# An MLP up projection with stationary weights, high and low token parts side by side, in a two-layer decoder trunk

**Profiler page.** The page is one execution under the profiler, slowest core; times in us unless marked ns, Lnnn a source line. Parts: engine busy times, 40 slices in busy tenths (PEclk is TensorE's granted clock), DMA queues, the critical chain, the costliest instruction groups (busy, mean ns, idle before and its releaser), DMA issues.

```text
span 2898.1 us, 32455 instructions
## 1 busy us (share of the span) xinstructions
PE 2866.7 (99%) x13098; PEld 2366.9 (82%) x13098; DVE 1695.5 (59%) x1720; ACT 1431.5 (49%) x1871; POOL 182.3 (6%) x205
## 2 busy tenths in 40 slices
PE   7999999999999999999999999999999999999999
PEld 6878888888888888888888788888888888888887
DVE  5688655655554555545566886555555555455554
ACT  5777644444443444434447776444444444444443
POOL 1114200000000000000001241000000000000000
PEclk8999999999999999999999999999999999999999
DMA  8555556755655556565566455667565565555654
GB/s 278 187 174 175 160 189 206 231 198 196 212 188 190 188 189 190 187 191 187 189 223 201 159 174 161 203 204 240 188 199 186 189 191 187 190 188 189 193 185 145
DMA packets 274758, 557.72 MB, mean 192 GB/s; under 512 B 13200, under 2 KB 13200, under 8 KB 272432
## 3 DMA queue, kind: packets, MB, share of 16 engines
q1 hardware_dynamic: 268288, 525.63, 55.2%
q0 software_dynamic: 5744, 28.97, 3.6%
q10 hardware_dynamic: 576, 1.05, 0.1%
HBM read 549.32 MB, written 6.29 MB: 192 GB/s over the span
## 4 chain that ended last, share of the span: by engine, by line
PE 97%; DMA 1%; ACT 1%; DVE 1%; issue 0%; POOL 0%; SPq 0%; ACTq 0%; POOLq 0%
PE acc L558 31%; PE acc L560 31%; PE acc L559 31%; PE tp L571 3%; DMA wide<-in_mem 1%; DMA raw<-in_w_in 1%; ACT hi L841 0%; PE sc L632 0%; PE tp L647 0%; DVE lo L1140 0%; PE sc L621 0%; PE sc L618 0%; ACT sc L859 0%; PE tp L644 0%; DVE bT_lo L1148 0%
## 5 line engine op out<-in xcount | busy, mean ns | idle before, releaser
L1140 DVE TENSOR_TENSOR lo<-raw,hi 128x1024 fp32r<-128x1024 f32 x1008 | 1236.3, 1228 | 1163.9 <-ACT hi L841 1158.9
L841 ACT ACTIVATE hi<-raw 128x1024 fp32r<-128x1024 f32 x1008 | 1055.7, 1048 | 1393.4 <-PE acc L560 1378.2
L558 PE MATMUL acc<-hi,hT_hi 128*128 128x512 f32 x2304 | 914.9, 397 | 14.7 <-DVE lo L1140 14.7
L560 PE MATMUL acc<-hi,hT_lo 128*128 128x512 f32 x2304 | 900.5, 391 | 0.0
L559 PE MATMUL acc<-lo,hT_hi 128*128 128x512 f32 x2304 | 899.2, 390 | 0.0
L558 PE MATMUL acc<-hi,bT_hi 128*128 128x512 f32 x1408 | 554.7, 394 | 0.0
L560 PE MATMUL acc<-hi,bT_lo 128*128 128x512 f32 x1408 | 548.7, 390 | 0.0
L559 PE MATMUL acc<-lo,bT_hi 128*128 128x512 f32 x1408 | 548.2, 389 | 0.0
L558 PEld LDWEIGHTS acc<-hi,hT_hi 128*128 128x128 f32 x2304 | 434.0, 188 | 102.7 <-issue 10.5
L560 PEld LDWEIGHTS acc<-hi,hT_lo 128*128 128x128 f32 x2304 | 433.5, 188 | 92.9
L559 PEld LDWEIGHTS acc<-lo,hT_hi 128*128 128x128 f32 x2304 | 434.2, 188 | 86.3
(11 more groups left out here) (226 smaller groups left out, 1481.1 us busy)
## 6 DMA issues: line engine op xcount, KB each, us to landing
raw<-in_w_in SPq DMA_DIRECT2D x160, 1024.0 KB, 5.0
raw<-in_w_up SPq DMA_DIRECT2D x128, 1024.0 KB, 5.2
raw<-in_w_down SPq DMA_DIRECT2D x128, 1024.0 KB, 5.1
raw<-in_w_out SPq DMA_DIRECT2D x32, 1024.0 KB, 5.1
raw<-in_w_mem_kv SPq DMA_DIRECT2D x16, 1024.0 KB, 5.1
raw<-in_w_attn_o SPq DMA_DIRECT2D x16, 1024.0 KB, 5.1
raw<-in_w_conv_o SPq DMA_DIRECT2D x8, 1024.0 KB, 5.2
raw<-in_w_mem_o SPq DMA_DIRECT2D x8, 1024.0 KB, 5.1
```

What stands on the lines that cost most here:

```text
L558: pe.matmul(o, a1, w1, start=first and dk == 0, stop=False)
L560: mm = pe.matmul(o, a2, w1, start=False, stop=last and dk == 1)
L841: act.activation(hi[:, u % 4, :, 0:w], raw[:, c, 2 * (u % 2):2 * (u % 2) + 2, 0:w], ACT.Copy).then_inc(hi_ready, 1)
L1140: dve.tensor_tensor(lo[:, u % 4, :, 0:w], raw[:, u // 2, 2 * (u % 2):2 * (u % 2) + 2, 0:w], hi[:, u % 4, :, 0:w].bitcast(F32), ALU.subtrac ...
```

**Starting point.**

| what | before |
|---|---|
| median of three runs | 2899.25 us |
| the profiled execution's own time | 2899.94 us |
| its span | 2898.1 us |
| PE busy | 2866.7 us (99%) |
| PEld, DVE, ACT busy | 2366.9, 1695.5, 1431.5 us |
| one weight load of a full tile (128x128) | 188 ns |
| the chain of waits, share of PE | 97% |
| queue of the weight DMAs (q1) | 268288 packets, 525.63 MB, 55.2% |
| 854 to 936 us, in the first layer's MLP | PE 82.00 us busy, granted clock 1.00, DMA share 0.59, 191 GB/s |
| 1526 to 1546 us, with loads of 80 columns among the others | DMA share 0.65, 214 GB/s |
| 0 to 20 us | PE 5.52 us busy, granted clock 0.82, DMA share 0.89, 264 GB/s |
| 20 to 80 us | PE 55.60 us busy, granted clock 0.92, DMA share 0.75, 267 GB/s |

**Reference program.**

```python
for l in range(DEPTH):
    h = rms_norm(x, norm1_g[l])
    proj = h @ w_in[l]                  # attention, indexer, convolution, memory and gate columns
    ...
    x = x + merged @ w_out[l]
    h2 = rms_norm(x, norm2_g[l])
    x = x + jnp.square(jax.nn.relu(h2 @ w_up[l])) @ w_down[l]
```

**Change tried.** In the up projection the weights become the stationary operand. `hT_hi` and `hT_lo` become the two halves of one tensor `hT`, so that one matmul of 512 columns multiplies a 128x128 tile of high weights by the high and low tokens side by side, and one of 256 columns multiplies the tile of low weights by the high tokens. A unit is now four row blocks of 128 by 256 hidden channels: 8 matmuls of 512 and 8 of 256 columns. The output has hidden channels on partitions, so the two fills a block (64 of 224 in both layers) go. It leaves PSUM in another way: ScalarE copies the low half, VectorE adds it to the high half and squares with relu, ScalarE rounds, VectorE subtracts, once in four units. The norm's scale, squared, is applied where the down projection is added to `x`, by two instructions for one. The weights of the up projection come in pieces of 1 KB, still 1 MB a DMA. The last block of the norm is needed at unit 3 of the first quarter (before: unit 6), and its fills are both done after unit 1. At the start, the gains and blocks of `x` are loaded on one queue, each block after the one before it has landed; the second part of `mem` is asked for once `x` is there, and the store of `x` comes behind the first part of `mem`.

```diff
@@ -62,6 +62,7 @@
 
 FRONT = 11
 UNITS = 8
+UP_GROUPS = 8
 CHUNKS = 4
 (G_GLUA, G_GLUG, G_IQ0, G_IKW, G_IQ1, G_MK, G_MV, G_MQ, G_KV, G_Q0, G_Q1) = range(FRONT)
 
...
@@ -93,6 +94,7 @@
 
 
 NORM_FILL = [2, 3]
+UP_NORM_FILL = 1
 MEM_FILL = [[20, 21, 22, 23], [16, 17, 18, 19]]
 MEM_ORDER = [1, 0]
 TAPS_FILL = 6
...
@@ -106,7 +108,7 @@
 MK_FILL = [57, 58]
 MQ_FILL = [73, 74]
 K_FILL = [81, 82]
-Q_FILL = [[87, 88], [95, 97]]
+Q_FILL = [[88, 89], [95, 97]]
 CONV_OUT_FILL = [93, 95]
 CONV_ROW_FILL = [108, 109]
 HEAD_AT = [77, 80, 83, 86, 91, 93, 95, 97, 99, 101, 103, 105]
...
@@ -155,6 +157,7 @@
 
 IKW_TAKEN, IQ_TAKEN = 35, [33, 43]
 X_SQUARES, X_MEAN = 5, 6
+SQUARED_RSTD_AT = 20
 FIRST_SQUARES, FIRST_MEAN, FIRST_TURNS = [2, 4, 6, 8], 10, 9
 MEM_SQUARES, MEM_SCALED, MEM_MEAN = [11, 12], [12, 13], 14
 GLU_A_TAKEN, GLU_G_TAKEN, GLU_TANH = 12, 19, 20
...
@@ -242,8 +245,8 @@
         hi = at("hi", [P, 4, 2, COL], 32 * kb, F32R)
         lo = at("lo", [P, 4, 2, COL], 48 * kb, F32R)
 
-        hT_hi = at("hT_hi", [P, KT, SEQ], 64 * kb, F32R)
-        hT_lo = at("hT_lo", [P, KT, SEQ], 80 * kb, F32R)
+        hT = at("hT", [P, 2, KT, SEQ], 64 * kb, F32R)
+        hT_hi, hT_lo = hT[:, 0], hT[:, 1]
 
         bT_hi = at("bT_hi", [P, KT, SEQ], 96 * kb, F32R)
         bT_lo = at("bT_lo", [P, KT, SEQ], 112 * kb, F32R)
...
@@ -288,7 +291,8 @@
         moT_lo = at("moT_lo", [P, MEM_HEADS, SEQ], S + 50 * kb, F32R)
         relu = at("relu", [P, 2, 2, SEEN_KEYS], S + 22 * kb)
         index = at("index", [P, SEEN_KEYS], S + 28 * kb)
-        hidden = at("hidden", [P, 2, T, COL], S + 22 * kb)
+        up_half = at("up_half", [P, 2, 2, SEQ], S + 22 * kb)
+        up_sum = at("up_sum", [P, 2, 2, SEQ], S + 26 * kb)
         glu_a = at("glu_a", [P, T, CONV], S + 30 * kb)
         glu_g = at("glu_g", [P, T, CONV], S + 34 * kb)
         uT = at("uT", [P, CONV // P, TAPS - 1 + SEQ], S + 38 * kb)
...
@@ -448,7 +455,7 @@
         v_mo = w_mem_o.rearrange("l (c k p) n -> l c p k n", **chunked)
         v_co = w_conv_o.rearrange("l (c k p) n -> l c p k n", **chunked)
         v_out = w_out.rearrange("l (c k p) n -> l c p k n", **chunked)
-        v_up = w_up.rearrange("l (c k p) n -> l c p k n", **chunked)
+        v_up = w_up.rearrange("l (c k p) n -> l c p k n", p=P, k=8)
         v_down = w_down.rearrange("l (q c k p) n -> l q c p k n", c=CHUNKS, **chunked)
         v_glu_b = conv_in_b.rearrange("l (i n) -> l i n", i=2)
         v_gb = gate_b.rearrange("l (i n) -> l i n", i=3)
...
@@ -501,11 +508,21 @@
                 sp.sem_inc(waited, 1)
                 sp.dma_start(raw[:, c, :, 0:source.shape[-1]], source).then_inc(landed[c], 16)
 
+            def load_up(c, source):
+
+                sp.wait_ge(lo_ready, here.next("unit", 2))
+                sp.sem_inc(waited, 1)
+                sp.dma_start(raw[:, c].rearrange("p k (a n) -> p (k a) n", a=2), source).then_inc(landed[c], 16)
+
             for l in range(LAYERS):
                 for q, (g, c) in enumerate(FRONT_CHUNKS):
                     view, c0, w = FRONT_SRC[g]
                     if l == 0 and q < CB:
                         cols = slice(q * COL, (q + 1) * COL)
+                        if q > 0:
+                            sp.wait_ge(x_in[q - 1], 16)
+                            sp.sem_inc(waited, 1)
+                        sp.dma_start(gain[:, cols], rows(norm1_g[0, cols])).then_inc(first_gain[q], 16)
                         sp.dma_start(x_tok[:, :, cols], x_rows[:, :, cols]).then_inc(x_in[q], 16)
                     load(q % CHUNKS, view[l, c, :, :, c0:c0 + w])
                 for cb in range(CB):
...
@@ -520,9 +537,9 @@
                     for c in range(CHUNKS):
                         load(c, v_out[l, c, :, :, b * COL:(b + 1) * COL])
                 for qu in range(FFN // D):
-                    for b in range(CB):
-                        for c in range(CHUNKS):
-                            load(c, v_up[l, c, :, :, bass.ds(qu * D + b * COL, COL)])
+                    for g in range(UP_GROUPS):
+                        for c in range(2):
+                            load_up(2 * (g % 2) + c, v_up[l, c, :, :, bass.ds(qu * D + g * SEQ, SEQ)])
                     for b in range(CB):
                         for c in range(CHUNKS):
                             load(c, v_down[l, qu, c, :, :, b * COL:(b + 1) * COL])
...
@@ -558,6 +575,22 @@
                         pe.matmul(o, a1, w1, start=first and dk == 0, stop=False)
                         pe.matmul(o, a1, w2, start=False, stop=False)
                         mm = pe.matmul(o, a2, w1, start=False, stop=last and dk == 1)
+                mm.then_inc(unit_done, 1)
+
+            def up_unit(s, u, pair):
+
+                if u == 0:
+                    pe.wait_ge(acc_free[pair], here.next(f"acc{pair}"))
+                pe.wait_ge(lo_ready, here.next("unit") + 8)
+                for k in range(4):
+                    kt = 4 * u + k
+                    for j in range(2):
+                        row, c = divmod(k * SEQ + j * P, COL)
+                        w1, w2 = hi[:, s % 4, row, c:c + P], lo[:, s % 4, row, c:c + P]
+                        first, last = kt == 0, kt == KT - 1
+                        pe.matmul(acc[:, pair, j, :], w1, hT[:, :, kt, :], start=first, stop=last, skip_group_check=True)
+                        mm = pe.matmul(acc[:, pair, j, 0:SEQ], w2, hT_hi[:, kt], start=False, stop=last,
+                                       skip_group_check=True)
                 mm.then_inc(unit_done, 1)
 
             def fill(name, tiles):
...
@@ -761,26 +794,19 @@
 
                 for m in range(8 * UNITS):
                     g, u = divmod(m, UNITS)
-                    pair = (1, 0)[g % 2]
                     if first and m == 0:
                         emptied_before(2)
-                    if first and m == 6:
+                    if first and m == 3:
                         emptied(("norm", CB - 1, 0), ("norm", CB - 1, 1))
                     if g < CB:
-                        unit(u, hT_hi, hT_lo, (2 * u, 2 * u + 1), COL, pair, u == 0, u == UNITS - 1)
+                        up_unit(m, m % 4, (1, 0)[m // 4 % 2])
                     else:
-                        if m == 32:
-                            emptied(("hidden", 2, 1))
-                        if m == 38:
-                            emptied(("hidden", 3, 1))
-                        unit(u, bT_hi, bT_lo, (2 * u, 2 * u + 1), COL, pair, u == 0, u == UNITS - 1)
-                    b, t = divmod(m - 11, UNITS)
-                    if b in range(CB) and t in range(T):
-                        if t == 0:
+                        if g == CB:
                             pe.wait_ge(hid_ready, here.next("hid_ready"))
-                        fill(("hidden", b, t), [hidden[:, b % 2, t, k * P:(k + 1) * P] for k in range(4)])
-                    if first and m in NORM_FILL:
-                        norm_fill(CB - 1, NORM_FILL.index(m))
+                        unit(u, bT_hi, bT_lo, (2 * u, 2 * u + 1), COL, (1, 0)[g % 2], u == 0, u == UNITS - 1)
+                    if first and m == UP_NORM_FILL:
+                        for t in range(T):
+                            norm_fill(CB - 1, t)
                     if last:
                         norm_fills(m - CB * UNITS)
 
...
@@ -1067,30 +1093,26 @@
                     split(m % UNITS, COL)
                     if first and m == X_SQUARES:
                         x_squares(CB - 1)
-                    if first and m - 4 in NORM_FILL:
-                        take_norm(CB - 1, NORM_FILL.index(m - 4))
-                    b, r = divmod(m - 12, UNITS)
-                    if r == 0 and b in range(CB):
-                        if first and b == 0:
-                            act.wait_ge(rstd_ready, here.next("rstd_ready"))
-                        block_done(b * UNITS + 7)
+                    if first and m == UP_NORM_FILL + 3:
                         for t in range(T):
-                            ins = act.activation(hidden[:, b % 2, t], acc[:, (1, 0)[b % 2], t], ACT.Relu,
-                                                 scale=rstd[:, 2, t:t + 1])
-                        ins.then_inc(hid_relu, 1)
-                        act.wait_ge(hid_relu, here.next("hid_relu"))
-                        act.sem_inc(acc_free[(1, 0)[b % 2]], 1)
-                    b, t = divmod(m - 15, UNITS)
-                    if b in range(CB) and t in range(T):
-                        take_high(("hidden", b, t), bT_hi[:, 4 * b:4 * b + 4, t * P:(t + 1) * P])
+                            take_norm(CB - 1, t)
+                        here.next("rstd_ready")
+                    g, r = divmod(m - 8, 4)
+                    if r == 0 and g in range(UP_GROUPS):
+                        block_done(4 * g + 3)
+                        if g >= 2:
+                            act.wait_ge(up_square, here.now("up_square") - 1)
+                        act.activation(up_half[:, g % 2], acc[:, (1, 0)[g % 2], :, SEQ:2 * SEQ], ACT.Copy
```

(100 more changed lines are left out.)

**Outcome.** Change in run time: -0.4%.

The kernel takes 2886.46 us after the change, the median of five runs (2885.25 to 2887.28), against 2899.03 us for five runs of the kernel before: a ratio of 0.996, 95% interval 0.9949 to 0.9972. It is 12.6 us faster, where 34 were forecast.

A forecast was written before the change was run, and what follows sets the result against it. TensorE was taken to bound the MLP, with 97% of the chain of waits there. The sum was 2899 - 29 (fills) - 9 (start) + 4 (short matmuls) = 2865 us, range 2846 to 2888.

The forecast's parts named there:

- The fills: On TensorE's path in the MLP: the change removes 64 fills at 0.45 us each, 28.8 us.
- The price of matmuls of 256 columns: Up projection: 256 columns cost about half of 512 (0.116 against 0.227 us); 2 ns allowed for each of 2048, 4 us.
- The strongest way to a slower kernel: Up projection: the 0.188 us load of a full tile doesn't hide behind 256 columns; 147 us more, 3012 us; slower 0.07.
- The start: At the start TensorE loses 14.7 us in three waits for split weights; 9 us together should go.
- the first weights: At the start of the kernel: the first weights should land some 5 us earlier.
- the stall on `mem`: Between 20 and 80 us, where the chain goes through the load of mem: 4.4 us lost, 4 us should go.
- The DMA: Weight queue, share 55%: pieces of 1 KB cost by the byte, so the DMA stays under TensorE.
- VectorE and ScalarE: Their new work fits between their splits, and accumulators come free about a unit before their next use.

**Why the prediction was right in its direction and wrong in its size.**

**The fills.** The prediction had taking out 64 transposing fills at 0.45 us each, 28.8 us. Right, a little low: eight fills cost 2.90 + 1.11 = 4.0 us in each of the eight pairs of an up and a down stage, of 32 units each (89.94 and 88.16 us, where 32 x 12 matmuls at 0.2267 us make 87.05), 0.50 us each, 32 us in all. They stood on TensorE's own path, which is never idle in the MLP.

**The price of matmuls of 256 columns.** This is the step that failed, and the main cause of the outcome. The prediction took a matmul of 256 columns as costing half of one of 512, allowed 2 ns for each of 2048, and had 4 us; the transposes and a stream with tiles of 80 columns were its evidence. The up stage without its fills should have been 87.05 us and is 90.44: 8 x 3.4 = 27 us are paid back, which is 13.3 ns for each pair of a long and a short matmul, and eats most of what the fills gave. What the runs showed in its place:

- It is a price of short matmuls. With only matmuls of 512 columns in the new up projection each took 0.2267 us, as before; with only 256 columns each took 0.1200, not 0.1133. That is 6.7 ns of the 13.3.
- The rest, 6.6 ns a pair, comes with the mixture of long and short ones. With the same matmuls grouped, eight long then eight short, 4.2 of them went: the stage fell from 90.44 to 89.36 us and the kernel to 2879.17 us.
- More than half of the 13.3 ns hangs on the stationary tiles. With all of them cut from 128 to 80 columns (loads of 148 instead of 188 ns, and 80 output partitions instead of 128) a pair fell by 8.2 ns and the kernel to 2870.15 us; with only the low tiles cut, by 6.6 ns, to 2874.45 us. This is another cut through the same 13.3 ns and doesn't add to the first two.
- It is neither the token parts' place in memory nor the pieces of 1 KB nor the clock: with the parts side by side, and with pieces of 2 KB, the stage stayed at 90.44 us, and the granted clock there was 1.00 in every kernel.

So the evidence was read too widely. Tiles of 80 columns had shown a pace that full tiles don't keep. The transposes, each with its load of a full tile, were priced at 0.11 us; a fill of four measured 0.50 us, 0.125 each, and that is already more than the 0.113 of half a long matmul. What stays open is the mechanism. Whether it is the length of the load or the width of the product that costs was not parted; 5.1 ns a pair remain with the narrow tiles; and why the tile of the short matmul, whose load has the 0.23 us of the long one to hide behind, counts for more than the other was not settled.

The Trainium skill, in "TensorE: Matmul & The Clock Gate", section "LDWEIGHTS (loading the stationary operand)", has a load's time grow with its columns, P / 1.2 ns, whatever the rows: an estimate of 40 ns between 128 and 80 columns. This case's trace agrees in the difference (188 and 148 ns), though its loads are some 80 ns longer than 107 and 67. The same page, section "Back-to-back issue gap", says that in a stream of loads and matmuls both set the spacing. The runs with cut tiles fit that, though they narrowed the product too: 353, 347 and 345 ns a pair with none, the low and all of the tiles cut.

**The strongest way to a slower kernel.** It was that a load of 188 ns would set the pace of short matmuls, 147 us more. It didn't come: the starts of loads are as little as 0.117 us apart, so their 188 ns overlap. The measured price, 27 us, is under a fifth of it.

**The start.** The prediction had 9 us: 5 for the first weights and 4 for the stall on `mem`. With the old start alone put back the kernel took 2890.26 us, 3.8 more, and its span was 4.9 us longer, so about half of the 9 came. The 5 us came: with the old start the first unit began at 16.57 us, with the new one at 11.59. The 4 us failed. The stall on `mem`, two waits of 0.8 and 3.4 us with the old start, did go, but the new order made waits of its own: 3.3 us for the normed tokens (1.0 with the old start) and 1.9 us for the convolution's taps (none), whose request moved from 3.75 to 27.89 us, behind the wait for `x`. From the first unit to the MLP both starts took the same, 728.3 and 728.4 us. The traces of the kernels before and after differ by more, 7.6 us at the first unit and 5.85 us after the memory's part of the first layer; the rest of that, about 1 us, is not tied to the start.

**What the prediction didn't have.** The fill of `q` put one unit later took away a wait of 1.5 us in each layer, and the part of each layer in which it lies fell by 1.8 us (184.19 to 182.37, and 184.24 to 182.36 us). That this move did it is read from the traces, where the wait stands at that fill and is gone also with the old start put back; no run undid it alone.

**The DMA.** The prediction had pieces of 1 KB costing by the byte. Right: with pieces of 2 KB the kernel took 2885.41 us with the same up stage of 90.44 us, and the queue's share had risen by one point.

**VectorE and ScalarE.** They were held to fit between the splits, and did: no wait for them shows in the MLP, with VectorE busy 61% for 59%.

The sum then reads -32 for the fills, +27 for the short matmuls, -6 up to the point where the two traces are 5.85 us apart (4.9 of it by the new start) and -4 at `q`, which is -15 against the 14.3 us between the two spans.

**What to carry to other kernels.**

When matmuls are cut or joined into new lengths, columns alone don't give their price: take the pace of a stream with the same moving length and the same stationary width, and count each change of length. Here regrouping short matmuls behind long ones gave 7 us back for an edit of the loop order. When a request is moved ahead in a queue, ask who stood behind it: the wait that is taken away at one place can come back at the next. A change that only frees a busy engine of small work is worth no more than what its new inner loop leaves of it, so price the inner loop to the nanosecond when it runs two thousand times.

**What the runs showed of the hardware.**

At a granted clock of 1.00 (2.4 GHz), the pure streams, in which each matmul has its own load of a full tile, took 226.7 ns with 512 columns and 120.0 with 256. The 256 columns between them cost 106.7 ns, one column a cycle. By that, 512 columns are 213.3 ns, and 13.3 ns stand above the columns in both streams. The Trainium skill, in "TensorE: Matmul & The Clock Gate", section "Back-to-back issue gap", has about 2.5 ns above the columns for an isolated matmul at the full clock; these float32r streams show 13.3, and here the measurement decides.

With tiles of 80 columns and 256 moving, the indexer's matmuls of the kernel before keep about 0.115 us in their stream, so what stands above the columns is not one constant. And alternating 512 with 256 costs 353.3 ns a pair, 6.6 more than the two pure prices together (346.7), which no single number for a matmul foretells. Two loads in such a stream overlap each other: the starts of the loads at the long and at the short matmul are 0.117 us apart, and each lasts 0.188 us.
